# A two-layer transformer trunk on one core: units run tile by tile and a norm's squares summed per half

## The chip, the cores and the metric

The kernel runs on one core of one Trainium2 chip. The metric is the time of one execution on the device in microseconds (us), given as the median of several runs. TensorE multiplies matrices, VectorE (DVE) and ScalarE (ACT) work on elements, GpSimd (POOL) does masks and some loads, SyncE (SP) issues the weight loads.

## The reference

A batch of one sequence of 256 tokens with 1024 features, all in fp32, passes two layers. Each sub-layer is followed by a norm, `x = LayerNorm(alpha * x + f(x))`:

```
layer 0: f = concat(stick_breaking(8 heads), gated retention(8 heads)) @ w_out     norm 0
         f = (silu(x @ w_gate) * (x @ w_up)) @ w_down      (hidden size 2816)      norm 1
layer 1: f = chunk_attention(16 heads, relative bias) @ w_out                      norm 2
         f = top-2-of-8 mixture of such SwiGLU experts     (hidden size 3584)      norm 3

layer_norm(x, g, b):
    mu  = mean(x);  var = mean((x - mu)^2)
    return (x - mu) * rsqrt(var + 1e-5) * g + b
```

## The kernel before

The tokens are two tiles of 128 partitions. Weights come in units of 128 x 2048 numbers (1 MB): SyncE loads them into 7 slots of `raw`, ScalarE rounds each to a high part `w_hi` (`round_unit`, L1102), and VectorE subtracts to get the low part `w_lo` (`rest_unit`, L1373), each in 3 slots. A product of fp32 accuracy is three TensorE matmuls, high by high, low by high, high by low (`mm3`, L641). Units are numbered through the program: `U_OUT` = 14 (4 units of the first output projection), `U_FF` = 18 (22 units), `U_DOWN` = 40 (11 units), `U_QKV` = 51 (12 units), then `U_OUT2` and `U_MOE`. A rounding waits until the unit three before it has been used by TensorE (`unit_used`); a load waits until VectorE has finished the unit seven before it (`lo_ready`).

The order of the work is written out by hand, the same on every engine. For the two attention parts it is a table (`PLAN_0`, L85, and `PLAN_1`, L121): "unit" is a projection unit, "round" and "rest" the two steps of a unit to come, "sb_scores", "sb_sums", "sb_values" the three steps of a pair of stick-breaking heads (scores, sums of log terms, weighted values), and ("out", n) one output unit n // 2 on the token tile n % 2. `rows` (L691) runs such a unit: for each tile two row chunks `kk` by two column halves `h`, 12 matmuls. Its `a_ready` makes it wait until the attention result of the chunk has been split in two parts. The down projection calls `rows` with both tiles in one go.

A norm (ScalarE L1183, VectorE L1491, TensorE `turn_x` L712) runs over the two tiles. For a tile VectorE adds the residual to the sums in PSUM in two halves of 512 columns, each with a running sum (L1522), computes the negative mean (L1531), and writes the centred row times `g` to PSUM (`centre`, L1497). ScalarE squares all 1024 columns about the mean with a running sum (L1190) and takes the square root (L1193). VectorE inverts it and scales the two halves (`scale`, L1503 to L1508). VectorE's order is residual 0, mean 0, centre 0, residual 1, mean 1, scale 0, centre 1, scale 1. `tile0_done` lets tile 0 begin before tile 1's product has ended. TensorE meanwhile runs filler products (`spin`, L648, their number in `SPIN`, L116), waits for the last square (which writes to a PSUM bank that it needs), transposes tile 0 (8 transposes), runs filler again, and transposes tile 1 as soon as its halves are scaled. ScalarE and VectorE then split the transposed result, and the next projection begins.

```
    ("out", 2), ("out", 3), ("round", 18), ("rest", 18), ("sb_sums", 2),
    ("out", 4), ("sb_sums", 3), ("sb_values", 2),
    ("out", 5), ("sb_values", 3), ("round", 19),
    ("out", 6), ("out", 7),
...
SPIN = ((13, 5), (13, 2), (13, 5))
```

Of the kernel before, what the change touches and what calls it, by code (L numbers as in the profile page):

```python
# [23 lines left out]
ALU = mybir.AluOpType  # L24
# [76 lines left out]
    ("out", 2), ("out", 3), ("round", 18), ("rest", 18), ("sb_sums", 2),  # L101
    ("out", 4), ("sb_sums", 3), ("sb_values", 2),
    ("out", 5), ("sb_values", 3), ("round", 19),
    ("out", 6), ("out", 7),
# [11 lines left out]
SPIN = ((13, 5), (13, 2), (13, 5))  # L116
# [51 lines left out]
def trunk_kernel(nc, x, xT, ln_g, ln_b, w_in, gn_g, w_out, w_gate, w_up, w_down, w_qkv, bias_win,  # L168
                 w_out2, w_router, b_router, e_gate, e_up, e_down, tables, consts, out):
    ctx = ExitStack()  # L170
    with ctx:
# [15 lines left out]
        small = sb(ctx, "small", [P, 64])  # L187
        idle = sb(ctx, "idle", [P, P])
# [4 lines left out]
        spare = small[:, 14:15]  # L193

# [160 lines left out]
        tile0_done = sem("tile0_done")  # L355
        ln_sq_done = sem("ln_sq_done")
# [283 lines left out]
        def _(pe):  # L640
# [50 lines left out]
            def rows(u, chunk, aT, b0, first, last, tiles=range(TT), a_ready=None):  # L691
# [5 lines left out]
                for t in tiles:  # L697
                    for kk in range(2):
                        k = chunk + kk
                        if a_ready is not None and t == 0:  # L700
                            pe.wait_ge(a_ready, k + 1)
                        a = (aT[0][:, k, t * P:(t + 1) * P], aT[1][:, k, t * P:(t + 1) * P])
                        for h in range(2):
                            m = mm3(bank(b0 + 2 * t + h), a,
                                    (hi[:, kk, h * 512:(h + 1) * 512], lo[:, kk, h * 512:(h + 1) * 512]),
                                    first and kk == 0, last and kk == 1)
# [5 lines left out]
            def turn_x(n, b0):  # L712

                spin(SPIN[n][0], b0 + 3)
                pe.wait_ge(ln_sq_done, TT * (n + 1))
# [146 lines left out]
            for k in range(DOWN_UNITS):  # L862
                pe.wait_ge(hT_hi_ready, k + 1)
                pe.wait_ge(hT_lo_ready, k + 1)
                rows(U_DOWN + k, 2 * k, (hT_hi, hT_lo), 4, k == 0, k == DOWN_UNITS - 1)
# [235 lines left out]
        def _(act):  # L1101
# [81 lines left out]
            def norm(n, v, b0):  # L1183
# [4 lines left out]
                for t in range(TT):  # L1188
                    act.wait_ge(ln_mean, TT * n + t + 1)
                    act.activation(ps[:, b0:b0 + 2, :], two(v[:, t, :]), ACT.Square,  # L1190
                                   bias=neg_mean[:, t:t + 1], accum_out=squares[:, t:t + 1]).then_inc(ln_sq_done, 1)
                    act.wait_ge(ln_sq_done, TT * n + t + 1)
# [26 lines left out]
            for k in range(DOWN_UNITS - 1):  # L1219
# [152 lines left out]
        def _(dve):  # L1372
# [118 lines left out]
            def norm(n, v, b0):  # L1491
# [19 lines left out]

                for t in range(TT):
                    if n < 3:
                        if t == 0:
                            dve.wait_ge(tile0_done, n + 1)
                        else:
                            dve.wait_ge(unit_used, (U_FF, U_QKV, U_MOE)[n])
                        for h in range(2):
                            r = v[:, t, h * 512:(h + 1) * 512]
                            if n == 0 and t == 0 and h == 0:  # L1520
# [422 lines left out]
```

## Time and profile before

| | us |
|---|---|
| median of 3 runs | 1435.59 |
| lowest and highest of them | 1433.39, 1436.1 |
| the profiled execution | 1435.83 |
| its span (first to last instruction) | 1434.0 |
| TensorE busy in the span | 1414.7 (99%) |
| VectorE, ScalarE, GpSimd busy | 1151.5, 947.9, 61.1 |

The profile is of one execution; 1435.83 us is that execution's own time and 1434.0 the span that its instructions cover. Rows of its timeline give the start in the span, the duration, the engine, the line of the kernel, and the operation with what it writes and reads; a bracket at the end tells how long the engine sat idle before it and what ended that. Several like operations in a row may stand as one ("x2"). "PE" is TensorE's matmul, "PEclk" the share of its full clock (2.4 GHz) that was granted.

### The profile page before, as it was taken

What the parts mean: (1) busy time and instruction counts of PE and PEld (TensorE: products, weight loads), DVE (VectorE), ACT (ScalarE), POOL (GpSimd) and SP (SyncE); (2) the same over time, 40 slices, a digit from 0 to 9 for tenths busy, and PEclk for the clock granted to TensorE, in tenths of its full rate; (3) what the DMA queues carried; (4) which work ended last, traced back from release to release, by engine and by line L of the source; (5) the groups of instructions that cost most, each with busy time, mean ns of one, the idle gap of its engine ahead of it and who ended that gap; (6) DMA issues with size and microseconds to landing.
All of it is one profiled execution on the core that took longest, in us unless ns stands there. A gap on an engine that the chain in (4) does not pass through costs nothing.

```text
span 1434.0 us, 19301 instructions
## 1 busy us (share of the span) xinstructions
PE 1414.7 (99%) x7130; PEld 1187.3 (83%) x7130; DVE 1151.5 (80%) x901; ACT 947.9 (66%) x772; POOL 61.1 (4%) x87
## 2 busy tenths in 40 slices
PE   9999999999999999999999999999999999999996
PEld 7988888889888888888888888888888888888885
DVE  6465777646657899988898898898889889889997
ACT  5375444434656677877777687787777768768774
POOL 0011000000001000000000000000000000001000
PEclk9999999999999999999999999999999999999999
DMA  9832655556444899999999999999999999999992
GB/s 360 331 118 88 219 192 177 195 187 235 146 148 130 311 367 383 351 395 396 353 393 394 356 374 394 396 344 396 396 342 396 394 359 378 395 396 345 396 395 91
DMA packets 197113, 444.97 MB, mean 310 GB/s; under 512 B 7216, under 2 KB 30768, under 8 KB 196800
## 3 DMA queue, kind: packets, MB, share of 16 engines
q1 hardware_dynamic: 191856, 425.22, 80.9%
q0 software_dynamic: 4656, 18.45, 3.5%
q8 instruction: 37, 0.61, 0.2%
q10 hardware_dynamic: 544, 0.52, 0.1%
q14 instruction: 20, 0.16, 0.0%
HBM read 438.41 MB, written 5.77 MB: 310 GB/s over the span
## 4 chain that ended last, share of the span: by engine, by line
PE 93%; DVE 4%; ACT 2%; issue 1%; DMA 0%; POOL 0%; DVEq 0%
PE ps L644 26%; PE ps L646 26%; PE ps L645 26%; PE ps L856 6%; PE ps L858 3%; PE ps L1008 2%; DVE ps L1497 1%; DVE x_tok L1522 1%; DVE x_tok L1508 0%; PE ps L963 0%; ACT w_hi L1106 0%; PE ps L744 0%; DVE w_lo L1376 0%; PE ps L651 0%; DMA ret_qkT<-xT 0%
## 5 line engine op out<-in xcount | busy, mean ns | idle before, releaser
L1742 DVE TENSOR_TENSOR w_lo<-raw,w_hi 128x2048 fp32r<-128x2048 f32 x261 | 595.5, 2291 | 85.2 <-ACT w_hi L1276 84.8
L1276 ACT ACTIVATE w_hi<-raw 128x2048 fp32r<-128x2048 f32 x261 | 501.2, 1920 | 168.2 <-PE ps L646 168.2
L644 PE MATMUL ps<-w_hi,g_hi 128*128 128x512 f32 x672 | 266.3, 396 | 0.0
L646 PE MATMUL ps<-w_lo,g_hi 128*128 128x512 f32 x672 | 262.2, 390 | 0.0
L645 PE MATMUL ps<-w_hi,g_lo 128*128 128x512 f32 x672 | 261.8, 390 | 0.0
L1376 DVE TENSOR_TENSOR w_lo<-raw,w_hi 128x2048 fp32r<-128x2048 f32 x67 | 153.3, 2291 | 86.1 <-ACT w_hi L1106 86.1
L1106 ACT ACTIVATE w_hi<-raw 128x2048 fp32r<-128x2048 f32 x67 | 128.4, 1917 | 135.7 <-PE ps L858 69.6
L1742 DVE TENSOR_TENSOR xT_both<-raw,xT_both 128x2048 fp32r<-128x2048 f32 x72 | 164.8, 2288 | 12.5 <-ACT xT_both L1276 12.4
L1276 ACT ACTIVATE xT_both<-raw 128x2048 fp32r<-128x2048 f32 x72 | 138.2, 1919 | 46.8 <-PE ps L646 46.8
L644 PE MATMUL ps<-w_hi,mT_hi 128*128 128x512 f32 x384 | 150.7, 393 | 0.0
L646 PE MATMUL ps<-w_lo,mT_hi 128*128 128x512 f32 x384 | 149.6, 389 | 0.0
L645 PE MATMUL ps<-w_hi,mT_lo 128*128 128x512 f32 x384 | 149.5, 389 | 0.0
L646 PEld LDWEIGHTS ps<-w_lo,g_hi 128*128 128x128 f32 x672 | 126.1, 188 | 27.0
L645 PEld LDWEIGHTS ps<-w_hi,g_lo 128*128 128x128 f32 x672 | 126.4, 188 | 24.9
L644 PEld LDWEIGHTS ps<-w_hi,g_hi 128*128 128x128 f32 x672 | 126.3, 188 | 24.7
L856 PE MATMUL ps<-xT_both,w_hi 128*128 128x512 f32 x352 | 124.5, 399 | 0.6 <-DVE xT_both L1380 0.6
L858 PE MATMUL ps<-xT_both,w_lo 128*128 128x256 f32 x352 | 98.9, 281 | 0.0
L646 PE MATMUL ps<-xT_both,g_hi 128*128 128x512 f32 x224 | 87.2, 389 | 0.0
L644 PE MATMUL ps<-xT_both,g_hi 128*128 128x512 f32 x224 | 87.1, 389 | 0.0
L645 PE MATMUL ps<-xT_both,g_lo 128*128 128x512 f32 x224 | 87.1, 389 | 0.0
L646 PEld LDWEIGHTS ps<-w_lo,mT_hi 128*128 128x128 f32 x384 | 72.1, 188 | 15.1
L645 PEld LDWEIGHTS ps<-w_hi,mT_lo 128*128 128x128 f32 x384 | 72.1, 188 | 14.5
(289 smaller groups left out, 2000.0 us busy)
## 6 DMA issues: line engine op xcount, KB each, us to landing
raw<-e_gate SPq DMA_DIRECT2D x112, 1024.0 KB, 8.1
raw<-e_up SPq DMA_DIRECT2D x112, 1024.0 KB, 8.3
raw<-e_down SPq DMA_DIRECT2D x112, 1024.0 KB, 8.1
raw<-w_qkv SPq DMA_DIRECT2D x12, 1024.0 KB, 5.1
raw<-w_in SPq DMA_DIRECT2D x11, 1024.0 KB, 18.4
raw<-w_gate SPq DMA_DIRECT2D x11, 1024.0 KB, 5.3
raw<-w_up SPq DMA_DIRECT2D x11, 1024.0 KB, 5.1
raw<-w_down SPq DMA_DIRECT2D x11, 1024.0 KB, 4.8
```

The source lines that it names most:

```text
L644: pe.matmul(o, a_hi, b_hi, start=first, stop=False, skip_group_check=True)
L645: pe.matmul(o, a_lo, b_hi, start=False, stop=False, skip_group_check=True)
L646: return pe.matmul(o, a_hi, b_lo, start=False, stop=last, skip_group_check=True)
L856: pe.matmul(o, hi[:, k, w], xT_both[:, k].rearrange("p a t -> p (a t)"), start=k == 0, stop=False, skip_group_check=True)
L858: m = pe.matmul(o[:, 0:T], lo[:, k, w], xT_hi[:, k, :], start=False, stop=k == KC - 1, skip_group_check=True)
L1008: m = pe.transpose(bank(6)[:, c * P:(c + 1) * P], m_h[:, b % 2, c * P:(c + 1) * P], ident)
L1106: act.activation(w_hi[:, u % SPLIT, :], raw[:, u % RAW, :], ACT.Copy).then_inc(hi_ready, 1)
L1276: act.activation(moe_hi(j), raw[:, u % RAW, :], ACT.Copy).then_inc(hi_ready, 1)
L1376: dve.tensor_tensor(w_lo[:, u % SPLIT, :], raw[:, u % RAW, :], w_hi[:, u % SPLIT, :].bitcast(F32), ALU.subtract).then_inc(lo_ready, 1)
L1497: dve.scalar_tensor_tensor(out=ps[:, b0 + 2 * t:b0 + 2 * t + 2, :], in0=two(v[:, t, :]), scalar=neg_mean[:, t:t + 1], in1=two(norm_gb[:, 0 ...
L1522: dve.scalar_tensor_tensor(out=r, in0=r, scalar=ALPHA, in1=bank(b0 + 2 * t + h), op0=ALU.mult, op1=ALU.add, accum_out=sums[:, t, h:h + 1]) ...
L1742: dve.tensor_tensor(moe_lo(j), raw[:, u % RAW, :], moe_hi(j).bitcast(F32), ALU.subtract).then_inc(lo_ready, 1)
```

## The change

The last two output units of layer 0 are run tile by tile (`out` 4, 6, then 5, 7), with the last head pair's sums ahead of `out` 4 and its values straight behind the third pair's. The last three down units are run tile by tile as well. In a unit that is the last of its projection, the two row chunks of column half 0 come ahead of those of half 1, in all three norms, and `half_done` tells when half 0 of tile 1 is finished.

In norms 0 and 1 ScalarE squares each half by itself. Both halves are squared about the mean of half 0 (`shift`), which is known one residual half sooner than the row's mean, and three operations on one column take the square of the distance between the two means off again. VectorE finishes tile 0 entirely before tile 1. Weight roundings that stood ahead of the norm on ScalarE (unit 19 in norm 0, units 51 and 52 in norm 1) stand between its tiles, and so does the remainder of unit 51 on VectorE. Filler products in norms 0 and 1 go from 13 and 5, 13 and 2, to 7 and 3, 6 and 3. Norms 2 and 3 keep their form.

```diff
-    ("out", 2), ("out", 3), ("round", 18), ("rest", 18), ("sb_sums", 2),
-    ("out", 4), ("sb_sums", 3), ("sb_values", 2),
-    ("out", 5), ("sb_values", 3), ("round", 19),
-    ("out", 6), ("out", 7),
+    ("out", 2), ("out", 3), ("round", 18), ("rest", 18), ("sb_sums", 2), ("sb_sums", 3),
+    ("out", 4), ("sb_values", 2),
+    ("sb_values", 3), ("out", 6), ("out", 5), ("out", 7),
...
-SPIN = ((13, 5), (13, 2), (13, 5))
+SPIN = ((7, 3), (6, 3), (13, 5))
...
-                    for kk in range(2):
+                    for v in range(4):
+                        kk, h = (v % 2, v // 2) if last else (v // 2, v % 2)
                         k = chunk + kk
-                        if a_ready is not None and t == 0:
+                        if a_ready is not None and t == 0 and h == 0:
                             pe.wait_ge(a_ready, k + 1)
                         a = (aT[0][:, k, t * P:(t + 1) * P], aT[1][:, k, t * P:(t + 1) * P])
-                        for h in range(2):
-                            m = mm3(bank(b0 + 2 * t + h), a,
-                                    (hi[:, kk, h * 512:(h + 1) * 512], lo[:, kk, h * 512:(h + 1) * 512]),
-                                    first and kk == 0, last and kk == 1)
+                        m = mm3(bank(b0 + 2 * t + h), a,
+                                (hi[:, kk, h * 512:(h + 1) * 512], lo[:, kk, h * 512:(h + 1) * 512]),
+                                first and kk == 0, last and kk == 1)
+                        if last and t == 1 and v == 1:
+                            m.then_inc(half_done, 1)
...
-                pe.wait_ge(ln_sq_done, TT * (n + 1))
+                pe.wait_ge(ln_sq_done, squares_before[n + 1])
...
-            for k in range(DOWN_UNITS):
+            for k in range(DOWN_UNITS - 3):
                 pe.wait_ge(hT_hi_ready, k + 1)
                 pe.wait_ge(hT_lo_ready, k + 1)
-                rows(U_DOWN + k, 2 * k, (hT_hi, hT_lo), 4, k == 0, k == DOWN_UNITS - 1)
+                rows(U_DOWN + k, 2 * k, (hT_hi, hT_lo), 4, k == 0, False)
+            for t in range(TT):
+                for k in range(DOWN_UNITS - 3, DOWN_UNITS):
+                    pe.wait_ge(hT_hi_ready, k + 1)
+                    pe.wait_ge(hT_lo_ready, k + 1)
+                    rows(U_DOWN + k, 2 * k, (hT_hi, hT_lo), 4, False, k == DOWN_UNITS - 1, [t])
...
+                    q = TT * n + t
+                    if n < 2:
+                        if n == 0 and t == 1:
+                            round_unit(U_FF - 2 + SPLIT)
+                        if n == 1 and t == 1:
+                            round_unit(U_QKV - 3 + SPLIT)
+                            round_unit(U_QKV - 2 + SPLIT)
+                        act.wait_ge(ln_shift, 2 * q + 1)
+                        act.activation(bank(b0), v[:, t, 0:512], ACT.Square, bias=shift[:, t:t + 1],
+                                       accum_out=first_sq[:, t:t + 1]).then_inc(ln_sq_done, 1)
+                        act.wait_ge(ln_sq_done, 2 * q + 1)
+                        act.activation(part_var[:, t:t + 1], first_sq[:, t:t + 1], ACT.Identity, scale=1.0 / D,
+                                       bias=eps_col).then_inc(ln_part, 1)
+                        act.wait_ge(ln_shift, 2 * q + 2)
+                        act.wait_ge(ln_res, 2 * q + 2)
+                        act.activation(gap_sq[:, t:t + 1], sums[:, t, 1:2], ACT.Square, scale=1.0 / D,
+                                       bias=part_mean[:, t:t + 1]).then_inc(ln_gap, 1)
+                        act.activation(bank(b0 + 1), v[:, t, 512:D], ACT.Square, bias=shift[:, t:t + 1],
+                                       accum_out=squares[:, t:t + 1]).then_inc(ln_sq_done, 1)
+                        act.wait_ge(ln_part, q + 1)
+                        act.wait_ge(ln_gap, q + 1)
+                        act.activation(offset[:, t:t + 1], gap_sq[:, t:t + 1], ACT.Identity, scale=-1.0,
+                                       bias=part_var[:, t:t + 1]).then_inc(ln_off, 1)
+                        act.wait_ge(ln_off, q + 1)
+                        act.wait_ge(ln_sq_done, 2 * q + 2)
+                        act.activation(std[:, t:t + 1], squares[:, t:t + 1], ACT.Sqrt, scale=1.0 / D,
+                                       bias=offset[:, t:t + 1]).then_inc(ln_std, 1)
+                        continue
...
-            for k in range(DOWN_UNITS - 1):
+            for k in range(DOWN_UNITS - 3):
...
+                def residual(t, h):
+                    if t == 0:
+                        dve.wait_ge(tile0_done, n + 1)
+                    elif h == 0:
+                        dve.wait_ge(half_done, n + 1)
+                    else:
+                        dve.wait_ge(unit_used, (U_FF, U_QKV, U_MOE)[n])
+                    r = v[:, t, h * 512:(h + 1) * 512]
+                    if n == 0 and t == 0 and h == 0:
+                        dve.wait_ge(aux_landed[0], 16)
+                    dve.scalar_tensor_tensor(out=r, in0=r, scalar=ALPHA, in1=bank(b0 + 2 * t + h),
+                                             op0=ALU.mult, op1=ALU.add,
+                                             accum_out=sums[:, t, h:h + 1]).then_inc(ln_res, 1)
+
+                def first_mean(t):
+                    dve.wait_ge(ln_res, 4 * n + 2 * t + 1)
+                    dve.tensor_scalar(shift[:, t:t + 1], sums[:, t, 0:1], -2.0 / D, None, ALU.mult
+                                      ).then_inc(ln_shift, 1)
+                    dve.tensor_scalar(part_mean[:, t:t + 1], sums[:, t, 0:1], -1.0 / D, None, ALU.mult
+                                      ).then_inc(ln_shift, 1)
+
+                def mean(t):
+                    dve.tensor_scalar(neg_mean[:, t:t + 1], sums[:, t, 0:1], sums[:, t, 1:2], -1.0 / D, ALU.add,
+                                      ALU.mult).then_inc(ln_mean, 1)
+
+                if n < 2:
+                    for t in range(TT):
+                        if n == 1 and t == 1:
+                            rest_unit(U_QKV - 3 + SPLIT)
+                        residual(t, 0)
+                        first_mean(t)
+                        residual(t, 1)
+                        dve.wait_ge(ln_res, 4 * n + 2 * (t + 1))
+                        mean(t)
+                        if t == 0:
+                            dve.wait_ge(aux_landed[2], 32 * (n + 1))
+                        centre(t)
+                        scale(t)
+                    return
...
-            for k in range(DOWN_UNITS - 2):
+            for k in range(DOWN_UNITS - 3):
```

On ScalarE, around norm 0. Before: the last two exponentials and copies of the head pairs, unit 19's rounding, and the norm of both tiles.

```order
L1177 ACTIVATE sb_w<-ps 128x768 [waits sb_pv,sb_summed] x2
L1109 ACTIVATE xT_both<-ps 128x256 [waits sb_pv] x2
L1106 ACTIVATE w_hi<-raw 128x2048 [waits unit_used,raw_landed5]
L1187 ACT_TABLE_LOAD
L1187 ACTIVATE small<-small 128x1 [waits eps_ready]
L1190 ACTIVATE ps,small<-x_tok,small 128x1024 [waits ln_mean]
L1193 ACTIVATE small<-small 128x1 [waits ln_sq_done]
```

The changed kernel, from the table load to the start of tile 1:

```order
L1201 ACT_TABLE_LOAD
L1201 ACTIVATE small<-small 128x1 [waits eps_ready]
L1211 ACTIVATE ps,halves<-x_tok,halves 128x512 [waits ln_shift]
L1214 ACTIVATE halves<-halves,small 128x1 [waits ln_sq_done]
L1218 ACTIVATE halves<-small,halves 128x1 [waits ln_res,ln_shift]
L1220 ACTIVATE ps,small<-x_tok,halves 128x512
L1224 ACTIVATE halves<-halves 128x1 [waits ln_gap,ln_part]
L1228 ACTIVATE small<-small,halves 128x1 [waits ln_sq_done,ln_off]
L1120 ACTIVATE w_hi<-raw 128x2048 [waits unit_used,raw_landed5]
```

Two operations a tile have become six, three of them waiting for ScalarE's own results, and the rounding of unit 19 has moved from ahead of the table load to between the tiles.

On VectorE, norm 1, from the remainders of the weight units on. Before:

```order
L1376 TENSOR_TENSOR w_lo<-raw,w_hi 128x2048 [waits hi_ready] x9
L1522 SCALAR_TENSOR_TENSOR x_tok,small<-x_tok,ps 128x512 [waits tile0_done]
L1522 SCALAR_TENSOR_TENSOR x_tok,small<-x_tok,ps 128x512
L1531 TENSOR_SCALAR small<-small 128x1 [waits ln_res]
L1497 SCALAR_TENSOR_TENSOR ps<-x_tok,small,norm_gb 128x1024 [waits ln_mean,aux_landed2]
L1522 SCALAR_TENSOR_TENSOR x_tok,small<-x_tok,ps 128x512 [waits unit_used]
```

The changed kernel:

```order
L1418 TENSOR_TENSOR w_lo<-raw,w_hi 128x2048 [waits hi_ready] x8
L1564 SCALAR_TENSOR_TENSOR x_tok,small<-x_tok,ps 128x512 [waits tile0_done]
L1570 TENSOR_SCALAR halves<-small 128x1 [waits ln_res]
L1572 TENSOR_SCALAR halves<-small 128x1
L1564 SCALAR_TENSOR_TENSOR x_tok,small<-x_tok,ps 128x512 [waits tile0_done]
L1576 TENSOR_SCALAR small<-small 128x1 [waits ln_res]
L1539 SCALAR_TENSOR_TENSOR ps<-x_tok,small,norm_gb 128x1024 [waits ln_mean,aux_landed2]
L1545 RECIPROCAL small<-small 128x1 [waits ln_std]
L1550 SCALAR_TENSOR_TENSOR x_tok<-ps,small,norm_gb 128x512 [waits ln_centred,ln_rstd]
L1550 SCALAR_TENSOR_TENSOR x_tok<-ps,small,norm_gb 128x512
L1418 TENSOR_TENSOR w_lo<-raw,w_hi 128x2048 [waits hi_ready]
L1564 SCALAR_TENSOR_TENSOR x_tok,small<-x_tok,ps 128x512 [waits half_done]
```

Tile 0's scaling and one weight remainder now stand ahead of tile 1's residual, which waits for half of its product only.

## Rows read from the trace of the kernel before

**Rows 1.** The page: busy share of each engine, and the chain that ended last

```profile
PE 1414.7 (99%) x7130; PEld 1187.3 (83%) x7130; DVE 1151.5 (80%) x901; ACT 947.9 (66%) x772; POOL 61.1 (4%) x87
...
PE 93%; DVE 4%; ACT 2%; issue 1%; DMA 0%; POOL 0%; DVEq 0%
```

**Rows 2.** Window of the first norm: PE, PEld, DVE, ACT, POOL busy (count), PEclk, DMA share

```profile
136.00:143.50 7.50, 6.62 (x54) 5.78 (x52) 6.89 (x15) 3.65 (x10) 1.07 (x2) 1.00 0.00 0
```

**Rows 3.** Timeline of the first norm: start us, us, engine, line, operation

```profile
135.78 0.39 PE L646 MATMUL ps<-w_lo,xT_both 128*128 128x512 f32 x1
136.01 3.06 PE L651 MATMUL ps<-idle 128*128 128x128 f32 x26
139.23 1.09 PE L722 MATMUL ps<-cst,x_tok 128*128 128x128 f32 x8 [0.16 <-ACT ps L1190]
141.53 1.31 PE L722 MATMUL ps<-cst,x_tok 128*128 128x128 f32 x8
143.47 0.47 PE L856 MATMUL ps<-xT_both,w_hi 128*128 128x512 f32 x1 [0.63 <-DVE xT_both L1380]
...
133.48 0.69 DVE L1522 SCALAR_TENSOR_TENSOR x_tok<-x_tok,ps 128x512 f32<-128x512 f32 x1 [2.15 <-PE ps L646]
134.82 0.21 DVE L1531 TENSOR_SCALAR small<-small 128x1 f32<-128x1 f32 x1
136.35 0.68 DVE L1522 SCALAR_TENSOR_TENSOR x_tok<-x_tok,ps 128x512 f32<-128x512 f32 x1
138.01 1.41 DVE L1508 SCALAR_TENSOR_TENSOR x_tok<-ps,small,norm_gb 128x512 f32<-128x512 f32 x2
140.72 1.41 DVE L1508 SCALAR_TENSOR_TENSOR x_tok<-ps,small,norm_gb 128x512 f32<-128x512 f32 x2
...
135.07 1.12 ACT L1190 ACTIVATE ps<-x_tok,small 128x1024 f32<-128x1024 f32 x1 [0.87 <-DVE small L1531]
136.35 0.30 ACT L1193 ACTIVATE small<-small 128x1 f32<-128x1 f32 x1
```

**Rows 4.** Timeline of the second norm

```profile
327.54 0.39 PE L646 MATMUL ps<-w_lo,hT_hi 128*128 128x512 f32 x1
...
322.58 1.92 ACT L1106 ACTIVATE w_hi<-raw 128x2048 fp32r<-128x2048 f32 x1 [3.52 <-PE ps L646]
...
319.09 2.29 DVE L1376 TENSOR_TENSOR w_lo<-raw,w_hi 128x2048 fp32r<-128x2048 f32 x1 [3.15 <-ACT w_hi L1106]
332.48 1.41 DVE L1508 SCALAR_TENSOR_TENSOR x_tok<-ps,small,norm_gb 128x512 f32<-128x512 f32 x2
```

**Rows 5.** Timeline, ScalarE: Exp with a bias column; two small operations

```profile
375.43 0.50 ACT L1248 ACTIVATE c_p<-c_s,c_max 128x256 f32<-128x256 f32 x1
...
453.75 0.29 ACT L1193 ACTIVATE small<-small 128x1 f32<-128x1 f32 x1
453.95 0.24 ACT L1109 ACTIVATE wr_hi<-wr 128x64 fp32r<-128x64 f32 x1
```

**Rows 6.** Timeline: product after the last head pair, and the split it waits for

```profile
130.39 0.50 PE L644 MATMUL ps<-w_hi,xT_both 128*128 128x512 f32 x1
...
130.91 0.42 DVE L1380 TENSOR_TENSOR xT_both<-ps,xT_both 128x256 fp32r<-128x256 f32 x1 [3.59 <-ACT xT_both L1109]
...
444.93 0.50 PE L644 MATMUL ps<-w_hi,xT_both 128*128 128x512 f32 x1
445.75 0.40 PE L644 MATMUL ps<-w_hi,xT_both 128*128 128x512 f32 x1
...
445.45 0.42 DVE L1380 TENSOR_TENSOR xT_both<-ps,xT_both 128x256 fp32r<-128x256 f32 x1 [2.14 <-ACT xT_both L1109]
```

**Rows 7.** Windows at the start and at the end, columns as in rows 2

```profile
5.00:7.00 2.00, 0.50 (x5) 0.34 (x4) 1.48 (x3) 2.00 (x5) 0.00 (x0) 1.00 1.06 385
1424.00:1425.00 1.00, 0.11 (x1) 0.00 (x0) 0.86 (x4) 0.67 (x1) 0.00 (x0) 1.00 0.00 0
1428.00:1429.00 1.00, 0.00 (x0) 0.00 (x0) 1.00 (x3) 0.85 (x3) 0.00 (x0) 0.68 0.00 0
```

More of the change, by code:

```diff
@@ L187, in trunk_kernel @@
         small = sb(ctx, "small", [P, 64])
+        halves = sb(ctx, "halves", [P, 16, TT])
         idle = sb(ctx, "idle", [P, P])
@@ L193, in trunk_kernel @@
         spare = small[:, 14:15]
+        shift, part_mean, first_sq, part_var, gap_sq, offset = (halves[:, n, :] for n in range(6))
+        squares_before = (0, 2 * TT, 4 * TT, 5 * TT, 6 * TT)
         st = ExitStack()
@@ L355, in trunk_kernel @@
         tile0_done = sem("tile0_done")
+        half_done = sem("half_done")
+        ln_shift = sem("ln_shift")
+        ln_part = sem("ln_part")
+        ln_gap = sem("ln_gap")
+        ln_off = sem("ln_off")
         ln_sq_done = sem("ln_sq_done")
@@ L1188, in norm @@
                 for t in range(TT):
-                    act.wait_ge(ln_mean, TT * n + t + 1)
+                    q = TT * n + t
[26 more added lines that the diff above has]
+                        continue
@@ L1190, in norm @@
+                    act.wait_ge(ln_mean, q + 1)
                     act.activation(ps[:, b0:b0 + 2, :], two(v[:, t, :]), ACT.Square,
                                    bias=neg_mean[:, t:t + 1], accum_out=squares[:, t:t + 1]).then_inc(ln_sq_done, 1)
-                    act.wait_ge(ln_sq_done, TT * n + t + 1)
+                    act.wait_ge(ln_sq_done, squares_before[n] + t + 1)
                     act.activation(std[:, t:t + 1], squares[:, t:t + 1], ACT.Sqrt, scale=1.0 / D,
@@ L1510, in scale @@
                                                  ).then_inc(ln_done, 1)
-                for t in range(TT):
[L1513 to L1520, printed above, removed]
-                                dve.wait_ge(aux_landed[0], 16)
-                            dve.scalar_tensor_tensor(out=r, in0=r, scalar=ALPHA, in1=bank(b0 + 2 * t + h),
-                                                     op0=ALU.mult, op1=ALU.add,
-                                                     accum_out=sums[:, t, h:h + 1]).then_inc(ln_res, 1)
+                def residual(t, h):
[11 more added lines that the diff above has]
+                                             accum_out=sums[:, t, h:h + 1]).then_inc(ln_res, 1)
@@ L1525, in norm @@
+                for t in range(TT):
+                    if n == 2:
+                        residual(t, 0)
+                        residual(t, 1)
                         dve.wait_ge(ln_res, 4 * n + 2 * (t + 1))
@@ L1530, in norm @@
                         dve.wait_ge(y_added, n_second * 4 + (1 + 2 * (t + 1)))
-                    dve.tensor_scalar(neg_mean[:, t:t + 1], sums[:, t, 0:1], sums[:, t, 1:2], -1.0 / D, ALU.add,
-                                      ALU.mult).then_inc(ln_mean, 1)
+                    mean(t)
                     if t == 0:
```

## The prediction

> **What bounds the kernel.** The page comes first: TensorE is busy 99% of the span, and the chain that ended last is 93% TensorE, 4% VectorE, 2% ScalarE [rows 1]. So only a TensorE gap, or filler on it, can be won. The window over the first norm shows such a place [rows 2]: of 7.50 us TensorE is busy 6.62, yet with filler products and 16 transposes, while VectorE is busy 6.89. The timeline shows its parts [rows 3]: the last product starts at 135.78, 13 filler products fill 3.06 us, transposes stand at 139.23 and 141.53, and the first feed-forward product starts at 143.47. Call a norm's last product start L; the next product is at L + 7.69. Its path is VectorE: residual of tile 0 at 133.48 (L - 2.30), residual of tile 1 at 136.35 (L + 0.57), scaling of tile 1 at 140.72 (L + 4.94), and 2.75 from there to the next product. The second norm has the same distance: 327.54 to 332.48 is 4.94 [rows 4]. From 143.47 on TensorE does the same work as now, so each us by which the scaling of tile 1 comes sooner after L is a us of the span, in two norms.
>
> **The change, part by part.** *Tile 0 sooner.* One unit on one tile is 12 products, 0.227 us apart (135.78 to the filler's 136.01 [rows 3]), 2.72 us. Layer one's last two units and the last three down units are run tile by tile, so tile 0's sums are finished 2 or 3 such pieces before L: its residual can start 0.42 after its last product (now 133.48, against L - 2.72 = 133.06), at L - 5.02 in norm one and L - 7.74 in norm two.
>
> *One tile's chain in halves.* Old: the mean stands 1.34 after the residual's start, the square 1.59, the square root at 136.35 ends 3.17 after it [rows 3]. New, from the residual's start: half 0 takes 0.62 and the wait 0.10 (1.34 is twice 0.62 and 0.10), the small operation 0.21, then 0.04 to ScalarE: square of half 0 at 0.97. Its length is not in the trace. A 256-wide operation of the same form takes 0.50 [rows 5], the 1024-wide square 1.12 [rows 3]; the line between gives 0.71, the ends are 0.50 and 1.12. An operation that waits for it starts 0.16 after its end, as the square root does now: 1.84. Two small operations 0.20 apart (453.75 and 453.95 [rows 5]) put the second square at 2.24, the subtraction at 2.95, the square root at 3.28 after 0.30 and a wait, and its end at 3.58. So the halves make the tail of a tile 0.4 **longer**, as four operations are added and one fixed cost is paid twice. Scaling follows 0.2 later, at 3.80, and takes 1.32 (1.41 less the overlap): VectorE is free at 5.12. Centring, 1.32 with its wait (135.03, the mean's end, to 136.35, the next residual), runs from 1.93 to 3.25, under the wait for the square root.
>
> *Norm one.* L - 5.02 + 5.12 is L + 0.10; half 0 of tile 1 has been ready since L - 0.9, half 1 at L + 0.42, wanted at L + 1.1. Tile 1 is scaled at L + 0.10 + 3.80 = L + 3.90, against 4.94: **1.04 sooner**. The rounding that now stands between the tiles on ScalarE (1.92 [rows 4]) runs from L - 1.4 to L + 0.5, and the square of tile 1 starts at L + 1.07: hidden with 0.5 to spare.
>
> *Norm two.* Tile 0's square root ends at L - 7.74 + 3.58 = L - 4.16. There the rounding of the first QKV unit starts (its slot is free from L - 5.0), ends at L - 2.24, and VectorE's remainder (2.29, less 0.09 of overlap) keeps VectorE until L - 0.01; that is later than tile 0's scaling, L - 2.62. Tile 1 is scaled at L + 3.79: **1.15 sooner**. The second rounding, L - 2.2 to L - 0.3, is under it. The remainder was done 6 us earlier before, at 319.09 [rows 4], so one weight load is issued 6 us later and meets the bias load; neither is needed for over 10 us.
>
> *The transposes and filler.* The second square's end frees the banks at L + 3.2; tile 0's eight transposes take 0.82 and three fillers 0.71 (13 take 3.06), so TensorE is free at L + 4.7, just as tile 1's first half arrives (scaling start + 0.81: L + 4.7). No cost.
>
> *The last product's new order.* Column half 0 is now finished first, so the second row chunk, which holds the last head pair, is wanted after three products, not six: 0.82 after the start (444.93 to 445.75 [rows 6]). In layer two its split ends at 445.87; with 0.1 for the wait that is a **stall of 0.2**, in norm three, which gains nothing in return. In layer one the product would want it at 130.39 + 0.82 = 131.21 and it is there at 131.33 + 0.1: 0.2 again. There one switch from the small products to the large ones goes (0.34 instead of 0.23, 0.1 back). Moving the last pair's sums before "out 4" lets its weights be ready before its values: the two bodies swap, with nothing lost.
>
> Sum: 1.04 + 1.15 - 0.1 - 0.2 = **1.9 us**. The profiled execution took 1435.83 (span 1434.0); less 1.9 it is 1433.9. The median of the three runs is 0.24 lower, 1435.59, so I forecast **1433.7**. About 0.2% (2.9 us) is what a measurement of this kernel can tell from no change, so the forecast falls inside it.
>
> The halved squares: the row gives a fixed part of about 0.29 in ScalarE's operations (1.12 less 1024 columns at 0.81 ns) and 0.29 for a one-column one. The Trainium skill, VectorE: DVE Perf Modes, section The TRN2 errata, says that operations reading SBUF pay a fixed latency each, so that work should be tiled at 512 elements or more; that speaks against the halves and more against the added one-column operations. Its ScalarE figure (224 + columns, in cycles of 1.2 GHz) gives an estimate of 0.61 for a half and 0.19 for a column, where rows give 0.71 and 0.29; by it each tile's tail would be 0.4 shorter and the sum nearer 3.4 us. The rows are taken.
>
> **Rivals.** *(a) ScalarE's tail costs more.* If the half square cost 0.9 (towards its upper end) or the waits between small operations 0.1 more each, a tile's tail grows by 0.5, and as tile 0's tail and tile 1's follow each other the norm loses 1.0, nearly all of its gain. For it: the new chain has three waits on ScalarE's own results. Against it: the square root's wait of 0.16. Time: 1434.8 to 1436.2.
>
> *(b) The tail is shorter.* With a half square of 0.5, or the small operations overlapping, a tail loses 0.4 and a norm gains 0.8 more: 1431.6 to 1432.8. VectorE can begin tile 1 as early as L - 0.9, so there is room.
>
> *(c) Slower: the clock falls.* Filler drops from 13 products to 7 and 6. They end at L + 1.9 and L + 1.6, the transposes start at L + 3.2, so TensorE idles 1.3 to 1.5 us in a norm where it idled 0.16, followed by work with short gaps. If the granted clock fell from 2.4 to 1.2 GHz there, the products after it would take twice as long: the 16 transposes alone cost 1.9 us, a unit of 5.4 us another 5.4. Both norms together: 1436 to 1445, 1439 in the middle. It decides once the clock is below 1.00 in the window behind either norm. Against it: at the start, from 5 to 7 us, TensorE is busy 0.50 us of 2.00, 1.50 idle, at a clock of 1.00, and at the end the clock still reads 1.00 just after the last product and falls only about 4 us later [rows 7]. The Trainium skill, TensorE: Matmul & The Clock Gate, section A second HAM failure mode, tells of a kernel in which frequent short idles between groups of matmuls made the clock swing between its levels; by that rule this rival holds, at the same price. No row here shows such a swing.
>
> **Chances.** The sum as worked out, 1432.9 to 1434.7: 0.62. (b): 0.15. (a): 0.17. (c): 0.06. Range 1431.8 to 1435.8, which takes in (a), most of (b) and the spread of the runs (1433.39 to 1436.1), and leaves (c) out. Faster by over 0.2% means below 1432.7: (b) and a little of the first case, 0.23; slower 0.06; the rest, 0.71, within 0.2%.
>
> **What would show it.** In the profile after: residual of tile 0 at L - 5.0 and L - 7.7; tile 1's first residual within 0.2 of L; scaling of tile 1 at L + 3.9 and L + 3.8; the next product at L + 6.6; two squares of about 0.7 per tile, no table load among them; PEclk 1.00 in both windows; stalls of 0.2 before the last head pair's product in both layers. Wrong would be: tile 1's residual waiting on anything but VectorE's own work, a clock under 1.00, or a difference of over 3 us from elsewhere in the span.

## The result and the profile after

The changed kernel takes 1453.34 us (median of 4, 1452.64 to 1454.02) against 1435.63 (4 runs, 1433.39 to 1436.1): ratio 1.0126, 95% interval 1.0114 to 1.0139. It is slower by 17.7 us where 1.9 us less was forecast, and outside the range.

The norms come first (norm one, two and three are norm 0, 1 and 2 of the code). The timeline of norm one in the changed kernel (columns as in [rows 3]):

```profile
135.56 0.40 PE L653 MATMUL ps<-w_lo,xT_both 128*128 128x512 f32 x1
135.79 1.73 PE L658 MATMUL ps<-idle 128*128 128x128 f32 x14
138.57 1.09 PE L731 MATMUL ps<-cst,x_tok 128*128 128x128 f32 x8 [1.05 <-ACT ps L1220]
140.17 1.21 PE L731 MATMUL ps<-cst,x_tok 128*128 128x128 f32 x8
142.06 0.47 PE L865 MATMUL ps<-xT_both,w_hi 128*128 128x512 f32 x1 [0.67 <-DVE xT_both L1422]
...
130.55 0.69 DVE L1564 SCALAR_TENSOR_TENSOR x_tok<-x_tok,ps 128x512 f32<-128x512 f32 x1 [2.54 <-PE ps L653]
135.58 0.68 DVE L1564 SCALAR_TENSOR_TENSOR x_tok<-x_tok,ps 128x512 f32<-128x512 f32 x1
139.26 1.41 DVE L1550 SCALAR_TENSOR_TENSOR x_tok<-ps,small,norm_gb 128x512 f32<-128x512 f32 x2
...
136.48 0.69 ACT L1211 ACTIVATE ps<-x_tok,halves 128x512 f32<-128x512 f32 x1 [0.66 <-DVE halves L1570]
137.72 0.67 ACT L1220 ACTIVATE ps<-x_tok,halves 128x512 f32<-128x512 f32 x1
138.73 0.29 ACT L1228 ACTIVATE small<-small,halves 128x1 f32<-128x1 f32 x1
```

L, the start of the last product ahead of a norm, is 135.56. Tile 0's residual stands at L - 5.01 (L - 5.02 was forecast), tile 1's at L + 0.02, its scaling at L + 3.70 and the next product at L + 6.50, where it was at L + 7.69 [rows 3]. The norm does what it should, slightly better than forecast, and the clock over it stays at 1.00 (columns as in [rows 2]):

```profile
136.00:143.50 7.50, 5.78 (x44) 5.01 (x43) 6.44 (x15) 5.39 (x13) 1.10 (x2) 1.00 0.17 47
```

The loss must lie elsewhere, and two windows of 100 us, in gate and up (the two projections of the first feed-forward part) and in the MoE part (the mixture of experts), say where. Of the kernel before (columns as in [rows 2]):

```profile
150.00:250.00 100.00, 100.00 (x568) 86.76 (x567) 73.70 (x53) 44.25 (x36) 0.00 (x0) 1.00 0.60 196
...
1000.00:1100.00 100.00, 100.00 (x458) 82.86 (x457) 87.74 (x51) 75.20 (x51) 3.68 (x2) 1.00 1.01 377
```

and of the changed one:

```profile
150.00:250.00 100.00, 100.00 (x579) 87.43 (x578) 74.40 (x54) 44.91 (x37) 0.00 (x0) 1.00 0.62 199
...
1000.00:1100.00 100.00, 100.00 (x451) 81.47 (x450) 86.66 (x50) 73.21 (x51) 3.71 (x2) 1.00 0.99 368
```

In the MoE part TensorE is busy all the time at a clock of 1.00 in both, yet it starts 451 products where it started 458. No wait has grown: each product has. The groups by line show it (count, then busy us in all and mean ns of one), of before:

```profile
L644 PE MATMUL ps<-w_hi,g_hi 128*128 128x512 f32 x672 | 266.3, 396 | 0.0
L645 PE MATMUL ps<-w_hi,g_lo 128*128 128x512 f32 x672 | 261.8, 390 | 0.0
L644 PE MATMUL ps<-w_hi,mT_hi 128*128 128x512 f32 x384 | 150.7, 393 | 0.0
L856 PE MATMUL ps<-xT_both,w_hi 128*128 128x512 f32 x352 | 124.5, 399 | 0.6 <-DVE xT_both L1380 0.6
L644 PE MATMUL ps<-xT_both,w_hi 128*128 128x256 f32 x192 | 55.1, 287 | 0.6 <-DVE xT_both L1380 0.6
L644 PE MATMUL ps<-w_hi,hT_hi 128*128 128x512 f32 x88 | 34.2, 389 | 0.0
```

and after:

```profile
L651 PE MATMUL ps<-w_hi,g_hi 128*128 128x512 f32 x672 | 269.3, 401 | 0.0
L652 PE MATMUL ps<-w_hi,g_lo 128*128 128x512 f32 x672 | 265.1, 394 | 0.0
L651 PE MATMUL ps<-w_hi,mT_hi 128*128 128x512 f32 x384 | 152.9, 398 | 0.0
L865 PE MATMUL ps<-xT_both,w_hi 128*128 128x512 f32 x352 | 122.2, 394 | 0.7 <-DVE xT_both L1422 0.7
L651 PE MATMUL ps<-xT_both,w_hi 128*128 128x256 f32 x192 | 55.2, 287 | 0.7 <-DVE xT_both L1422 0.7
L651 PE MATMUL ps<-w_hi,hT_hi 128*128 128x512 f32 x88 | 34.7, 395 | 0.0
```

The name ahead in such a row is the operand that streams, the one behind it the operand that is loaded. All products with g, mT and hT are some 5 ns longer. Over the twelve groups with g and mT (4032 products) busy time rises from 1576.2 to 1596.9 us, **20.7 us**, and in the down projection by 1.5. The 256-column products are unchanged, and gate and up are even shorter. Gate and up, 704 products at 5.79 instead of 5.68 per us, give back 2.3. Together: 20.7 + 1.5, less 2.3 and less 2.6 in the norms (below), is 17.3; the spans differ by 16.9 (1450.9 against 1434.0).

What is common to g, mT and hT? The change declares a tensor of 32 numbers, `halves`, 128 bytes a partition, ahead of all of them; the pieces of the diff under "The change" leave that line out, and it stands in e2's edit below. raw, w, x_tok, xT_both, norm_gb, cst and small take 142080 bytes ahead of it; idle (512) follows, so hT_hi and y_sum started at 142592, which is 557 times 256, and now start 128 further on. w and xT_both have not moved. That (theory P, the place of the tensors), or the changed instruction stream (theory S), were the two theories.

### The profile page after: what moved, and what is told of

Read it like the earlier page. It is cut to its first block, busy times and chain, and to the rows that moved or that the text cites. A ratio compares the mean times of both kernels' runs of the same rounds, so it can differ in the third digit from the quotient of the medians.

```text
span 1450.9 us, 19291 instructions
## 1 busy us (share of the span) xinstructions
PE 1430.9 (99%) x7102; PEld 1185.8 (82%) x7102; DVE 1154.2 (80%) x909; ACT 950.8 (66%) x792; POOL 61.5 (4%) x87
## 4 chain that ended last, share of the span: by engine, by line
PE 93%; DVE 3%; ACT 2%; issue 1%; POOL 0%; DMA 0%; DVEq 0%
PE ps L651 26%; PE ps L653 26%; PE ps L652 26%; PE ps L865 6%; PE ps L867 3%; PE ps L1022 2%; ACT w_hi L1120 1%; DVE w_lo L1418 0%; PE ps L977 0%; PE ps L658 0%; DVE x_tok L1564 0%; PE ps L753 0%; DMA ret_qkT<-xT 0%; PE ps L741 0%; DVE ps L1539 0%
## 5 line engine op out<-in xcount | busy, mean ns | idle before, releaser
L651 PE MATMUL ps<-w_hi,g_hi 128*128 128x512 f32 x672 | 269.3, 401 | 0.0
L652 PE MATMUL ps<-w_hi,g_lo 128*128 128x512 f32 x672 | 265.1, 394 | 0.0
L653 PEld LDWEIGHTS ps<-w_lo,mT_hi 128*128 128x128 f32 x384 | 72.2, 188 | 16.9
```

Source lines behind the costliest of these rows:

```text
L651: pe.matmul(o, a_hi, b_hi, start=first, stop=False, skip_group_check=True)
L652: pe.matmul(o, a_lo, b_hi, start=False, stop=False, skip_group_check=True)
L653: return pe.matmul(o, a_hi, b_lo, start=False, stop=last, skip_group_check=True)
```

## The experiments

All are compared with the kernel before, run on the same chip. "Changed" is the changed kernel. A spacer is a tensor that nothing uses; a tensor of [P, n] takes 4n bytes a partition. In the expectations "pitch" is the distance from the start of one product to the start of the next.

| run | what | us, median | ratio, 95% interval |
|---|---|---|---|
| e1 | before, 128 bytes declared | 1455.41 | 1.0138 [1.0118, 1.0159] |
| e2 | changed, nothing moved | 1432.60 | 0.9982 [0.9971, 0.9992] |
| e3 | before, filler of the change | 1435.81 | 1.0001 [0.9991, 1.0012] |
| e4 | changed, filler of before | 1454.10 | 1.0129 [1.0109, 1.0150] |
| e5 | before, 256 bytes declared | 1435.26 | 1.0000 [0.9989, 1.0011] |
| e6 | before, 64 bytes declared | 1459.59 | 1.0173 [1.0144, 1.0203] |
| e7 | before, MoE tensors + 128 | 1455.79 | 1.0147 [1.0102, 1.0191] |
| e8 | before, mT + 128 | 1443.12 | 1.0051 [1.0029, 1.0074] |
| e9 | before, w + 128, rest + 256 | 1455.99 | 1.0149 [1.0131, 1.0168] |
| e10 | e2 again | 1432.21 | 0.9984 [0.9974, 0.9993] |
| e11 | e2, norm one alone | 1432.09 | 0.9987 [0.9978, 0.9996] |
| e12 | before itself | 1433.24 | one run |
| e13 | changed, 256 bytes declared | 1430.66 | 0.9976 [0.9966, 0.9986] |
| e14 | before, all operands + 128 | 1435.16 | 1.0001 [0.9990, 1.0011] |
| e15 | before, g_lo + 128 | 1444.50 | 1.0070 [1.0044, 1.0095] |
| e16 | before, w_lo + 128 | 1447.98 | 1.0088 [1.0058, 1.0117] |
| e17 | before, all operands + 64 | 1435.20 | 1.0001 [0.9990, 1.0013] |

### Place or stream (e1 to e4)

e1 is the kernel before with one line more:

```diff
         small = sb(ctx, "small", [P, 64])
+        halves = sb(ctx, "halves", [P, 16, TT])
```

> The kernel before, with only the new tensor of 128 bytes a partition declared and used by nothing, so that every tensor behind it lies 128 bytes further on. Theory P (place): the pitch of the 512-column products of the MoE part rises from 0.227 to 0.232 us because hT, g, mT and their neighbours moved; then this kernel takes about 1455 us. Theory S (stream): the pitch hangs on where the products stand in TensorE's instruction stream, which is not touched here; 1435.6 us.

e2 is the change without it:

```diff
-        halves = sb(ctx, "halves", [P, 16, TT])
+        halves = small[:, 16:48].rearrange("p (n t) -> p n t", t=TT)
```

> The changed kernel, with the 32 numbers of the new tensor put in columns of small that are dead by then, so that nothing moves in SBUF. Theory P: the whole gain of the norms stays and the MoE part keeps its 0.227 us: 1431 to 1434 us. Theory S: 1453 us, as the changed kernel.

e3 and e4 exchange only the numbers of filler products, in before (the piece below) and in the change (the reverse of it):

```diff
-SPIN = ((13, 5), (13, 2), (13, 5))
+SPIN = ((7, 3), (6, 3), (13, 5))
```

> The kernel before, with only the numbers of the filler products changed to those of the change (8 fewer ahead of the feed-forward part, 14 fewer ahead of the MoE part). Theory S: all products of the MoE part stand 14 products earlier in the stream, as after, and their pitch is 0.232 us: about 1453 to 1456 us. Theory P: 1435.6 us, or some tenths more or less from the clock; TensorE's wait for the norm simply grows by what the fillers no longer take.

> The changed kernel with the filler products of before: the products of the MoE part stand where they stood in the stream of before but for the waits. Theory S in its plain form (the number of products ahead decides): about 1435 us, up to 2 us more than predicted for the change since 18 fillers delay the first turn. Theory P: 1453 to 1456 us.

A declaration that nothing reads or writes costs 20 us (e1); without it the change is 0.18% faster than before (e2; 0.13% was forecast). The fillers make no difference (e3, e4). Theory P holds in all four, S in none. The profiled spans agree: e1 (1453.6 us) and the changed kernel (1450.9) pay for the same move, and the 2.7 us between them are what the rest of the change gains. e3 also settles rival (c): with 6 or 7 fillers in the old norm TensorE idles longer than after the change, and the windows over both norms read

```profile
136.00:143.50 7.50, 4.84 (x38) 4.01 (x36) 6.89 (x15) 3.65 (x10) 1.10 (x2) 1.00 0.00 0
328.00:335.50 7.50, 4.62 (x36) 3.79 (x35) 6.89 (x15) 3.65 (x9) 1.58 (x3) 1.00 0.77 283
```

busy 4.84 of 7.50 us where it was 6.62 [rows 2], and the clock stays at 1.00. In the changed kernel the work behind the idle keeps its length too: eight transposes take 1.09 us and the first feed-forward product 0.47, as in [rows 3]. The Trainium skill (TensorE: Matmul & The Clock Gate, A second HAM failure mode), cited in the prediction, tells of a clock that swings under frequent short idles; in these two norms it does not.

### How far, and which tensors (e5 to e8)

e5 and e6 put a spacer of another size behind small (the first piece below; e6 has 16 in place of 64), e7 one ahead of the MoE part's tensors (the second), e8 one ahead of mT (the third):

```diff
         small = sb(ctx, "small", [P, 64])
+        spacer = sb(ctx, "spacer", [P, 64])
...
+        spacer = sb(st, "spacer", [P, 32])
         y_sum = sb(st, "y_sum", [P, TT, D])
...
+        spacer = sb(st, "spacer", [P, 32])
         mT_hi = sb(st, "mT_hi", [P, 2, 4, P], F32R)
```

> The kernel before with an unused tensor of 256 bytes a partition where the change has its 128. Theory A (alignment: the products slow down where their operands start at an odd multiple of 128 bytes): everything stands on a multiple of 256 again, pitch 0.227 us in the down projection, 1435.5 us. Theory D (distance: any move away from the old places costs, for instance since two buffers now fall into the same part of SBUF): about 1455 us or another time than before.

> The same with 64 bytes. Theory A with 256 as the unit, any offset from it costs the same: 1455 us. Theory A with 128 as a special offset: another time, between 1435 and 1455 us.

> The kernel before with 128 bytes put only ahead of y_sum, so that only the tensors of the MoE part move (g_hi, g_lo, m_g, m_h, mT and the rest); hT, c_ and the ret_ tensors stay. The part's 4032 three-product operations at 5.2 ns more each are 21 us: if the place of a part's own tensors decides, 1455 to 1457 us with the down projection at 0.2267. If it is the place of something that is used all along (idle, or the tensors behind small), 1435.5 us.

> The kernel before with 128 bytes put between m_h and mT_hi, so that g_hi, g_lo, m_g and m_h stay and mT_hi, mT_lo move. Theory A1 (it is the start of a product's own operand, the weights that it loads): only the 1344 products with mT pay 5.2 ns, +7 us, 1442.5 us, the products with g keep 389 to 396 ns in the profile. Theory A2 (every product of the part is slowed by what other engines write or read at the moved places): all products of the part are slower, by a share of 20 us.

A shift of 256 costs nothing, one of 64 somewhat more than 128 (24 us). e7 has the whole MoE loss with the down projection at its old 389 ns, and e8 costs 7.6 us where 7 was expected. The rows of e8 by tile (smallest, middle and largest duration in ns, first and last start):

```profile
L645 PE MATMUL ps<-w_hi,g_hi x672: 388/390/482, 469.4 to 1416.1; 128*128 128x512 f32 x168
...
L645 PE MATMUL ps<-w_hi,mT_hi x384: 389/394/478, 491.8 to 1427.7; 128*128 128x512 f32 x192
```

Of before, for comparison:

```profile
L644 PE MATMUL ps<-w_hi,g_hi x672: 389/389/481, 469.6 to 1408.2; 128*128 128x512 f32 x168
```

So a product pays for the place of its own operands (A1). The g products, which stand between the mT products in time, have 390 ns in the middle, as they have in e5, where nothing is lost; so what other engines write at the moved places has no part that these rows show (A2 falls).

### Which operand (e9, e14 to e17)

e9 moves w and keeps all others on a multiple of 256:

```diff
+        spacer = sb(ctx, "spacer", [P, 32])
         w_hi = sb(ctx, "w_hi", [P, SPLIT, UC], F32R)
         w_lo = sb(ctx, "w_lo", [P, SPLIT, UC], F32R)
+        spacer2 = sb(ctx, "spacer2", [P, 32])
         x_tok = sb(ctx, "x_tok", [P, TT, D])
```

> The kernel before with 128 bytes put ahead of w_hi and 128 more ahead of x_tok: w_hi and w_lo start at an odd multiple of 128, all that lies behind moves by 256 and stays on a multiple of 256. In the down and MoE products w is the operand that streams, 512 columns; in gate and up and in the 256-column products it is the one that is loaded. If the start of the loaded operand decides: down and MoE keep 389 to 396 ns and a pitch of 0.2267 to 0.227, gate and up (704 products) and the 576 products of 256 columns pay up to 5.2 ns each, at most 6.7 us, 1435.5 to 1442 us. If the streamed operand counts too: down and MoE go to 394 to 401 ns and the time to 1455 us or more.

The streamed operand counts too: 1456 us. The projection products that stream w against a loaded xT_both, untouched in e1, now have 393 ns in the middle instead of 389 as well. A quarter of the MoE weights stream from xT_both, whose place still fits g, and these are mostly spared; the tile view of e9:

```profile
L646 PE MATMUL ps<-w_hi,g_hi x672: 390/393/480, 470.8 to 1428.1; 128*128 128x512 f32 x168
L646 PE MATMUL ps<-xT_both,g_hi x224: 387/389/399, 479.2 to 1422.1; 128*128 128x512 f32 x112
L648 PE MATMUL ps<-xT_both,g_hi x224: 389/393/398, 479.7 to 1422.6; 128*128 128x512 f32 x112
```

The third product of a triple with g (L648) has 393 ns although its own operands match; why is open. Gate and up, where w is the loaded operand, settle nothing: 571 starts in the window from 150 to 250 us lie between the 568 and 579 that this part shows with nothing moved (e12, below).

Up to here "each operand must start on a multiple of 256" explained everything. e14 leaves out e9's second spacer, so that streamed and loaded operands all stand 128 off; e17 does that with 64 bytes ([P, 16]).

> The kernel before with 128 bytes ahead of w_hi and nothing behind, so that the streamed and the loaded operands of all products start at an odd multiple of 128. If the cost belongs to each operand (5.2 ns for the loaded one, 5.2 ns for the streamed one), the down and MoE products pay both: pitch 0.237 us, some 1475 us. If it belongs to the product (once one operand is off, the other adds nothing): 1456 to 1458 us.

> The kernel before with 64 bytes ahead of w_hi and nothing behind: all operands of the products start at 64 beyond a multiple of 256. Theory R: only the difference counts and it is 0, so 1435.3 us, although each operand crosses a multiple of 256 within a row. If a start that is not a multiple of 128 costs by itself: up to the 1459.6 us of the 64-byte shift.

Neither costs anything: 1435.16 and 1435.20 us, 458 products in the window from 1000 to 1100 us in e17 as before, and 389 ns, in e14:

```profile
L645 PE MATMUL ps<-w_hi,g_hi x672: 389/389/482, 469.3 to 1407.9; 128*128 128x512 f32 x168
```

Both of e14's theories were wrong. **No operand needs a place of its own; nothing is lost when the streamed and the loaded one have the same remainder modulo 256.** The differences tried are 0 and 256 (no loss), 64 and 128 (a loss).

e15 and e16 move one tensor alone, g_lo or w_lo, with spacers of 128 bytes ahead of it and behind it:

```diff
+        spacer = sb(st, "spacer", [P, 32])
         g_lo = sb(st, "g_lo", [P, KC, P], F32R)
+        spacer2 = sb(st, "spacer2", [P, 32])
```

> The kernel before with g_lo alone moved to an odd multiple of 128 (256 bytes more behind it, so that all others stay on a multiple of 256). If a product pays for its own loaded operand, only the 896 products with g_lo do, at 5.2 ns: +4.7 us, 1440 us, and the 1792 with g_hi keep their 389 to 396 ns. If it is the load of the next one that is late, the records of the group behind g_lo or ahead of it rise instead, for the same sum.

> The kernel before with w_lo alone at an odd multiple of 128 (another 128 behind it, so all others stay). Theory R (a product pays when its streamed operand and a loaded one differ modulo 256): of each three products only the third, which streams w_lo, pays 4 to 8 ns; the other two keep 389 ns in the middle. 88 + 672 + 384 = 1144 products, +4.6 to 9 us: 1440 to 1444 us. Theory C (what costs is each change of the remainder from one read to the next, whoever reads): the product before or behind the third rises too.

A product runs in a triple: w_hi with g_hi, w_hi with g_lo, w_lo with g_hi. e15, tile view:

```profile
L646 PE MATMUL ps<-w_hi,g_hi x672: 392/396/483, 467.1 to 1415.7; 128*128 128x512 f32 x168
L648 PE MATMUL ps<-w_lo,g_hi x672: 389/389/393, 467.6 to 1416.2; 128*128 128x512 f32 x168
...
L647 PE MATMUL ps<-w_hi,g_lo x672: 387/397/398, 467.4 to 1415.9; 128*128 128x512 f32 x168
```

The product with g_lo pays 8 ns, and the one ahead of it 7, while the third pays nothing. During the product ahead g_lo is loaded: a load starts with the product that it runs beside, as the timeline of before shows:

```profile
1000.48 0.39 PE L644 MATMUL ps<-xT_both,g_hi 128*128 128x512 f32 x1
1000.48 0.19 PEld L645 LDWEIGHTS ps<-xT_both,g_lo 128*128 128x128 f32 x1
1000.70 0.39 PE L645 MATMUL ps<-xT_both,g_lo 128*128 128x512 f32 x1
```

So two products of three pay, 10 us (1444.5 against 1434.3) instead of the 4.7 expected. Beside the product with g_lo the next g_hi is loaded, which matches the streamed w_hi; that product pays all the same, so a clash of the two reads that run side by side does not explain both rows. e16 took 13 us where 4.6 to 9 was expected, and its rows are mixed:

```profile
L646 PE MATMUL ps<-w_hi,hT_hi x88: 388/388/395, 267.4 to 327.2; 128*128 128x512 f32 x88
L648 PE MATMUL ps<-w_lo,hT_hi x88: 395/395/395, 267.9 to 327.6; 128*128 128x512 f32 x88
...
L646 PE MATMUL ps<-w_hi,g_hi x672: 388/392/481, 469.6 to 1420.3; 128*128 128x512 f32 x168
L647 PE MATMUL ps<-w_hi,g_lo x672: 387/393/398, 469.9 to 1420.5; 128*128 128x512 f32 x168
L648 PE MATMUL ps<-w_lo,g_hi x672: 390/395/398, 470.2 to 1420.8; 128*128 128x512 f32 x168
```

In the down projection only the third product pays, 6 ns, as theory R has it; with g the other two pay 3 and 4 ns as well, as C has it. Which pairs of reads pay, and why two neighbours with unlike remainders (7 and 8 ns) cost more than a uniform mismatch (4), stays open.

### What the norms are worth, and the version that beats both (e10 to e13)

e11 undoes norm two in e2: the branch for halves only for `n < 1`, the down units as before, `SPIN = ((7, 3), (13, 2), (13, 5))`. e12 is the kernel before, with nothing changed. e13 is the changed kernel with its tensor at 256 bytes:

```diff
-        halves = sb(ctx, "halves", [P, 16, TT])
+        halves = sb(ctx, "halves", [P, 32, TT])
```

> The changed kernel with its 32 numbers inside small once more, for a narrower interval of what the norms are worth. By the sum of the prediction 1.9 us under the kernel before (ratio 0.9987); the first time it was 0.9982.

> The same, with norm two, the order of the last down-projection units and its 15 filler products as before, so that norm one alone has the new form. By the prediction's terms 1.04 of the 2.2 us stay: 1.0 us under the kernel before, 1.2 us above the run of the whole change without the move.

> The kernel before itself, one more profiled execution. In its first one gate and up had a pitch of 0.1764 us, in e7 (the same instructions at the same places up to the MoE part) 0.1733. If that is a difference between executions and not between kernels, this one may show either; if it has 0.1764 again, e7 leaves that open.

> The changed kernel with its new tensor declared at 256 bytes a partition instead of 128 and nothing else different. If the multiple of 256 is the whole cause, this is as fast as the version without the move: 1432 to 1433 us, ratio to before 0.998. If the tensor's being there costs something of its own, it stays between 1433 and 1453 us.

e13 is the version to keep: 1430.66 us, 0.24% under before and 23 us under the change as made. It and e2 overlap in their intervals. The medians of e10 and e11 do not tell norm two apart, since the runs of one kernel lie on steps about 2 us apart (before: near 1433.3, 1435.5 and 1437.3). Their lowest runs do, on weaker ground: 1433.20 before, 1431.82 with norm one, 1430.66 with both (e10), so 1.4 and 1.2 us.

e12 explains one step. Its window in gate and up, from the very kernel of the first window above:

```profile
150.00:250.00 100.00, 100.00 (x579) 88.15 (x578) 74.45 (x54) 44.89 (x37) 0.00 (x0) 1.00 0.62 198
```

579 products, not 568, so the shorter gate and up of the changed kernel was a difference between executions (e7 and e12 have it, e14 and e17 have not), worth those 2.3 us. A second step lies at the start. e2 and e10 are one program; rows of its first projection products, one in e2 and then two in e10:

```profile
8.14 0.39 PE L651 MATMUL ps<-w_hi,xT_both 128*128 128x512 f32 x1
...
8.12 0.63 PE L651 MATMUL ps<-w_hi,xT_both 128*128 128x512 f32 x1
8.54 0.63 PE L652 MATMUL ps<-w_hi,xT_both 128*128 128x512 f32 x1
```

In e10, as in e4 and e5, the first eight or nine of them follow each other after 0.43 us instead of 0.23; the tenth starts at 10.51 instead of 8.82, 1.7 us later, and the spans are 1430.6 and 1428.8. The granted clock reads 1.00 there in both. What decides either step was not found.

## Why the prediction was wrong

**The step that failed** stands in one sentence of the first part: "From 143.47 on TensorE does the same work as now, so each us by which the scaling of tile 1 comes sooner after L is a us of the span". The work is the same, its pace is not. The prediction costed every instruction of the change and put the declaration of `halves` at nothing without a reason. It moved hT, g and mT by 128 bytes against w and xT_both: 4032 products at 5 ns, 20.7 us, and 1.5 in the down projection. No rival named it; the last sentence, "a difference of over 3 us from elsewhere in the span", was the one that caught it.

**The norms** themselves went as argued, but one term next to them did not. Compared at equal pace of gate and up, e13 against the profiled execution of before (567 and 568 products in that window, the first projection product at 6.91 and 6.92, spans 1431.4 against 1434.0), 2.6 us go where 1.9 were forecast: 1.2 in norm one, 1.4 in norm two, 0.3 ahead of norm one, less 0.2 in norm three. The rows of e13 for norm two:

```profile
325.84 0.68 DVE L1564 SCALAR_TENSOR_TENSOR x_tok<-x_tok,ps 128x512 f32<-128x512 f32 x1
329.53 1.41 DVE L1550 SCALAR_TENSOR_TENSOR x_tok<-ps,small,norm_gb 128x512 f32<-128x512 f32 x2
...
326.05 0.39 PE L653 MATMUL ps<-w_lo,hT_hi 128*128 128x512 f32 x1
332.32 0.35 PE L651 MATMUL ps<-xT_both,w_hi 128*128 128x256 f32 x1 [0.67 <-DVE xT_both L1422]
```

- Norm one: the next product at L + 6.50, 1.19 sooner (1.04 forecast). Tile 1's residual is at L + 0.02 (L + 0.10), and from there to its scaling 3.68 pass (3.80).
- Norm two: the scaling at L + 3.48 (L + 3.79), the next product at L + 6.27, 1.41 sooner than the 7.68 of before (1.15). The residual stands at L - 0.21, not L - 0.01.
- A half square takes 0.69 and 0.67 where 0.71 was taken; the one-column operations 0.29 and 0.30 as in [rows 3]. The second square starts 1.24 after the first (136.48 to 137.72), 1.27 being forecast. The estimate of 0.61 for a half and 0.19 for a column, from the Trainium skill, VectorE: DVE Perf Modes, The TRN2 errata, was too low for both, and the rows were nearer.
- Norm three loses 0.24 (0.2): its tile 1 is scaled 2.71 sooner than before in e13 (452.55 against 455.26), while norm two's was 2.95 sooner (329.53 against 332.48).
- The reordered units ahead of norm one were counted as a loss of 0.1 and gained 0.28. The stretch from the first product of "sb_sums" 2 to L, in before and then in e13:

```profile
118.93 0.59 PE L815 MATMUL ps<-sb_l,cst 128*128 128x256 f32 x2
...
118.92 0.59 PE L824 MATMUL ps<-sb_l,cst 128*128 128x256 f32 x2
127.43 0.47 PE L651 MATMUL ps<-w_hi,xT_both 128*128 128x512 f32 x1 [0.37 <-DVE xT_both L1422]
135.49 0.39 PE L653 MATMUL ps<-w_lo,xT_both 128*128 128x512 f32 x1
```

  It takes 16.85 us in before (L is 135.78 [rows 3]) and 16.57 in e13; e1, e3 and e12, in the old order, have 16.84 to 16.85, the changed kernel, e2, e4, e10 and e11 16.52 to 16.59. TensorE does wait for a split in the new order, 0.37 ahead of `out` 6, so more than that is won back; where was not taken apart. The total of 1.9 missed 2.6 by 0.7, and 0.4 of that is this term.

Rival (a) did not happen; (b) in part: the tails are 0.1 shorter, not 0.4. Rival (c) is excluded by e3, by the clock of 1.00 in the windows over both norms, and by the unchanged length of the products behind them.

## What to carry to other kernels

When a change declares or resizes a buffer, work out the start of every tensor behind it, modulo 256, and compare the streamed operand of each TensorE product with the loaded ones; padding that restores an equal remainder cost nothing here (e13). This is shown for float32 products of 512 columns. In a kernel like this one, which TensorE bounds, 5 ns on each of 4000 products outweighed what was left to win at its edges. And when the time moves by more than the edit can explain, count instructions in equal windows of the steady part before looking for a wait: busy 100% with fewer starts means that each one has grown.

## What the hardware showed

- Float32 products of 512 columns: 389 ns in the middle and 458 starts per 100 us with equal remainders of the operands modulo 256; 393 ns and 451 starts when the loaded one is 128 bytes off. Both 128 off (e14) or both 64 off (e17): no loss. The 256-column products of the projections, which stream xT_both, showed none (287 ns before, 286 with the loaded w 128 bytes off in e9).
- The record of the load hardly changes (188 ns in before, 188 to 189 in e1); the loss shows in the product's. The Trainium skill, TensorE: Matmul & The Clock Gate, section Step-by-step: what each phase is for, says that TensorE has two independent read ports into SBUF, so that the next load does not take read bandwidth from the running product. With equal remainders nothing here speaks against it; with unlike ones the products are 1% to 2% longer. So by these runs the places of the two operands together set a product's time. Whether the two reads meet was not measured, and e15 shows a product of 397 ns whose streamed operand matches the one loaded beside it.
- The pace of gate and up differs by 2% between executions of the same program (568 against 579 starts per 100 us) at the same granted clock, and the first projection products took 0.63 us instead of 0.39 in some executions with the clock read as 1.00 (e10 against e2).
